# A transformer layer on eight cores: GpSimd's element work goes to VectorE and ScalarE, the residual runs in pairs, and 24 products that nobody reads stand between the output projection's norm and the up projection

## The chip, the cores and the metric

One Trainium2 chip, eight cores, each running the same program on its own streams (two prompt streams' rows and four sample streams' rows a core). The metric is the device time in microseconds of the slowest core. Each core has TensorE (PE, matrix products), VectorE (DVE), ScalarE (ACT), GpSimd (POOL) and SyncE (SP); SP, ACT and POOL also issue transfers, each on a queue of its own.

## The reference

One layer of a streaming encoder, over 16 prompt streams of 2048 rows and 32 sample streams of 16 rows, model width 2048. Cut to what matters:

```python
h = rms_norm(x, g_mix_pre)
q_a, k_a, v_a, q_g, k_g, v_g, r_g, a_lo = split_in_proj(h @ w_in)
o_att = att_fn(q_a, k_a, v_a)                    # chunk-band attention with a bias
o_gla, s_gla = gla(q_g, k_g, v_g, log_a, state)  # gated linear attention
mix = concat([o_att, rms_norm(o_gla, g_gla) * silu(r_g)]) @ w_o
x = x + rms_norm(mix, g_mix_post)                # first residual
gate, val = split(rms_norm(x, g_ffn_pre) @ w_up) # 2 x 5632 columns
y = (silu(causal_conv3(gate)) * val) @ w_down
return x + rms_norm(y, g_ffn_post)               # second residual
```

rms_norm(x, g) is x / sqrt(mean(x^2) + eps) times g.

## The kernel before

A core runs nine tiles one after another (TILES). Tiles 0 to 3 and 8 have 512 rows, tiles 5 to 7 have 384, and tile 4 has 384 prompt rows and 64 sample rows. Activations lie transposed, features on the partitions, so a piece of 128 features is one 128 x nt operand, and 16 pieces make the model width (NKC = 16).

Per tile: the input projection (24 weight slabs of 2048 x 256) with the lanes of attention, linear attention and the tail of the tile before running beside it; the output projection (8 slabs); a norm and the first residual; the up projection (44 slabs, each with 128 gate and 128 value columns); the down projection (24 slabs), beside which the next tile's first norm runs. Lanes are generators; every eighth product of a dense chunk calls tick(), which lets each lane issue a step. A queue of an engine runs in the order in which the program issues.

Slabs: five slots. `next_slab(held)` issues loads ahead and gives the current slab. In tiles 0 to 2 a slab may still come from the fp32 weights, through GpSimd's software queue (it casts), with a lead of three slabs; a slab that has been used is stored once as bf16 (store_pass: the input projection's in tile 0, the others' in tile 0, 1 or 2), and from then on it comes from there through SP's queue. From tile 3 on the lead is four.

The stretch of the change. The output projection's product of a piece ends in `evac_post`: ScalarE squares it (L1176), VectorE scales it into Y (L1177), GpSimd adds the square into acc (L548, L550). `rms_from_acc` sums acc over partitions by one fp32 product with ones (L539, two instructions in the trace) and takes R = exp(-0.5 ln(.)) on ScalarE (L541, L543). Then, piece by piece, VectorE multiplies Y by R (L1201) and adds x (L1203), ScalarE makes the bf16 operand x1b (L1205) and the square (L1208), GpSimd adds it into acc, and TensorE multiplies x1b by the three first up slabs at once, in six PSUM banks (L1214). x1 goes to DRAM after the last piece, from ACT's queue. Then comes the fourth slab's gate half, the second norm, and the loop. A gate half: GpSimd copies two carried columns in (L1230), VectorE multiplies by R (L1231), ScalarE and VectorE do the convolution (L1243, L1246, L1249), GpSimd saves two columns (L1252), ScalarE applies SiLU (L1255), GpSimd multiplies by R (L1256). The value half is multiplied by that one slab later (L1262).

The tail of a tile runs in the next tile's input projection: Y times R on GpSimd (L593), plus x1 on VectorE (L595), x1 coming back in pairs through three slots by SP, y going out from ACT's queue. After the last pair SP reloads the attention's bias into Y's place; VectorE adds the bias to the scores (L665). In the sample tile GpSimd casts the cached keys and values (L876).

In the rows, sb_ and ps name SBUF and PSUM tiles: sb_RW the slab slots, sb_RB Y (and the bias and others), sb_RC x1b, sb_RA x or the activations, sb_RD squares or gates.

## Time and profile before

| | us |
|---|---|
| median of 3 timed runs | 6990.53 (6977.66 to 7268.38) |
| profiled execution | 6956.51 |
| its span, slowest core | 6955.5 |
| TensorE busy | 6128.3 (88%) |
| VectorE, ScalarE, GpSimd busy | 2366.1, 1709.1, 1795.3 |

A group row gives: line, engine, operation, out<-in, shape, count, then busy us and the mean ns of one, then the idle time of that engine just before these instructions and what ended it. A wait row gives: engine, tile and line that waited, what it waited for, then us in total, times and the longest. A timeline row gives: start (us from the span's start), us, engine, line, operation, in square brackets the idle time before it and what ended that; some rows join several instructions (x24). A window row gives: the stretch, its length, busy us and count of PE, PEld, DVE, ACT and POOL, the granted clock of TensorE as a share of full speed, the busy share of the DMA engines, and GB/s. Rows of DMA issues give the count, the size of each and the median us from issue to landing.

### The profile page before, as it was taken

To read this page: it belongs to the slowest core of one execution; us is meant where nothing else is said; L and a number is where in the kernel's file an instruction comes from. 1 tells how busy PE (TensorE), PEld (TensorE's weight loads), DVE (VectorE), ACT (ScalarE), POOL (GpSimd) and SP (SyncE) were. 2 spreads that over 40 slices of the span, in tenths; PEclk is the share of its full clock that TensorE was granted. 3 is DMA by queue.
4 is the path that set the end of the run, shared out by engine and by line. 5 is a ranking of instruction groups with operands and counts; after the bars stand their busy time and mean duration, and the time that the engine had idled before them with its cause. 6 is when DMAs were issued, how large, how long until landed. Compare 5 with 4: busy or idle time off the path is not lost.

```text
span 6955.5 us, 94163 instructions; the slowest of 8 cores (6909.4 to 6955.5 us)
## 1 busy us (share of the span) xinstructions
PE 6128.3 (88%) x33160; PEld 3212.6 (46%) x33160; DVE 2366.1 (34%) x3789; ACT 1709.1 (25%) x2763; POOL 1795.3 (26%) x2494
## 2 busy tenths in 40 slices
...
GB/s 203 216 163 184 200 187 130 194 212 214 188 152 203 213 218 184 148 154 191 159 183 165 154 178 211 146 212 231 185 181 209 243 164 184 231 192 151 145 160 137
DMA packets 214544, 1281.73 MB, mean 184 GB/s; under 512 B 24176, under 2 KB 45440, under 8 KB 86848
## 3 DMA queue, kind: packets, MB, share of 16 engines
...
## 4 chain that ended last, share of the span: by engine, by line
PE 65%; DMA 15%; DVE 8%; ACT 5%; issue 4%; POOL 3%; DVEq 0%; ACTq 0%; SPq 0%; POOLq 0%
PE ps L530 41%; PE ps L1308 13%; DMA sb_RW<-wall 7%; PE ps L1006 5%; DMA sb_xring<-xt 3%; DVE sb_RB L1203 2%; DVE sb_RB L1201 2%; DMA sb_RB<-biasD 2%; ACT sb_RD L1243 1%; PE ps L1162 1%; DMA yt<-sb_RB 1%; POOL sb_RD L1256 1%; DVE sb_RD L1246 1%; PE ps L660 1%; PE ps L636 1%
## 5 line engine op out<-in xcount | busy, mean ns | idle before, releaser
L530 PE MATMUL ps<-sb_RC,sb_RW 128*128 128x512 bf16 (+2 forms) x13824 | 2733.4, 360 | 129.6 <-DVE sb_RA L1262 78.4
L530 PEld LDWEIGHTS ps<-sb_RC,sb_RW 128*128 128x128 bf16 x13824 | 1353.0, 98 | 1510.2 <-issue 192.3
L1308 PE MATMUL ps<-sb_RA,sb_RW 128*128 128x512 bf16 (+2 forms) x6336 | 1272.7, 364 | 70.6 <-DMA sb_RW<-wall 58.9
L530 PE MATMUL ps<-sb_RD,sb_RW 128*128 128x512 bf16 (+2 forms) x4608 | 1042.2, 375 | 176.3 <-ACT sb_RB L1146 64.3
L1308 PEld LDWEIGHTS ps<-sb_RA,sb_RW 128*128 128x128 bf16 x6336 | 625.6, 99 | 720.1 <-issue 128.3
L1256 POOL TENSOR_TENSOR sb_RD<-sb_RD,sb_R 128x512 f32<-128x512 f32 (+2 forms) x396 | 458.9, 1159 | 1258.2 <-ACT sb_RD L1255 1258.2
L530 PEld LDWEIGHTS ps<-sb_RD,sb_RW 128*128 128x128 bf16 x4608 | 452.7, 101 | 636.4 <-issue 289.2
L1177 DVE TENSOR_SCALAR sb_RB<-ps,sb_cols 128x512 f32<-128x512 f32 (+2 forms) x288 | 199.1, 698 | 1279.0 <-PE ps L1308 674.9
L1243 ACT ACTIVATE sb_RD<-sb_RD,sb_convw 128x512 f32<-128x512 f32 (+2 forms) x440 | 322.6, 733 | 1150.3 <-DVE sb_RD L1231 1023.6
L1231 DVE TENSOR_TENSOR sb_RD<-ps,sb_R 128x512 f32<-128x512 f32 (+1 forms) x396 | 250.5, 633 | 968.3 <-PE ps L530 603.4
L1006 PE MATMUL ps<-sb_RW,sb_RD 128*128 128x256 bf16 (+1 forms) x4224 | 498.6, 276 | 26.6 <-DMA sb_RW<-wb 10.8
L1006 PEld LDWEIGHTS ps<-sb_RW,sb_RD 128*128 128x128 bf16 (+1 forms) x4224 | 416.7, 100 | 88.9 <-issue 31.0
L1246 DVE SCALAR_TENSOR_TENSOR sb_RD<-sb_RD,sb_convw 128x512 f32<-128x512 f32 (+2 forms) x440 | 286.7, 652 | 430.8 <-ACT sb_RD L1243 425.9
L550 POOL TENSOR_TENSOR sb_acc<-sb_acc,sb_RD 128x512 f32<-128x512 f32 (+2 forms) x270 | 335.4, 1242 | 348.8 <-ACT sb_RD L1176 249.9
L1255 ACT ACTIVATE sb_RD<-sb_RD 128x512 f32<-128x512 f32 (+2 forms) x396 | 233.1, 589 | 710.1 <-DVE sb_RD L1249 710.0
L1214 PE MATMUL ps<-sb_RC,sb_RW 128*128 128x512 bf16 (+2 forms) x864 | 209.1, 391 | 129.0 <-ACT sb_RC L1205 125.8
L550 POOL TENSOR_TENSOR sb_acc<-sb_acc,sb_RC 128x512 f32<-128x512 f32 (+2 forms) x135 | 157.8, 1169 | 620.9 <-ACT sb_RC L1176 618.5
L1249 DVE SCALAR_TENSOR_TENSOR sb_RD<-sb_RD,sb_convw 128x512 f32<-128x512 f32 (+2 forms) x440 | 286.6, 651 | 47.2 <-DVE sb_RD L1246 1.8
L1176 ACT ACTIVATE sb_RC<-ps 128x512 f32<-128x512 f32 (+2 forms) x144 | 78.4, 553 | 859.2 <-PE ps L1308 853.2
L671 ACT ACTIVATE sb_RB<-ps,sb_cols 128x512 bf16<-128x512 f32 (+2 forms) x296 | 194.0, 664 | 373.3 <-DVE ps L665 372.7
L1262 DVE TENSOR_TENSOR sb_RA<-ps,sb_RD 128x512 bf16<-128x512 f32 (+2 forms) x396 | 250.3, 632 | 14.4 <-PE ps L1308 8.5
L665 DVE TENSOR_TENSOR ps<-ps,sb_RB 128x128 f32<-128x128 f32 (+2 forms) x344 | 145.2, 430 | 306.9 <-PE ps L660 174.9
...
## 6 DMA issues: line engine op xcount, KB each, us to landing
sb_RW<-wb SPq DMA_DIRECT2D x660, 1024.0 KB, 5.6
sb_RW<-wall POOLq DMA_DIRECT2D x168, 1024.0 KB, 16.8
wb<-sb_RW SPq DMA_DIRECT2D x92, 1024.0 KB, 14.3
...
sb_xring<-xt SPq DMA_DIRECT2D x64, 512.0 KB, 11.1
sb_RA<-xt SPq DMA_DIRECT2D x24, 1024.0 KB, 14.6
x1d<-sb_RB ACTq DMA_DIRECT2D x20, 1024.0 KB, 11.0
...
```

The costliest lines, as they stand in the source:

```text
L530: P(lambda: nc.tensor.matmul(ps[:, 0:nt], lhsT=slab[:, kc, c0:c0 + 128], rhs=rhs[:, kc, 0:nt], start=(kc == 0), stop=(kc == NKC - 1)), rd= ...
L550: G(lambda: nc.gpsimd.tensor_tensor(out=acc[:, 0:nt], in0=acc[:, 0:nt], in1=src, op=ALU.add), rd=rd + [B_acc], wr=[B_acc])
L1006: P(lambda: nc.tensor.matmul(ps[0:rows, n * 256:(n + 1) * 256], lhsT=H[:, kc, c0:c0 + rows], rhs=slab[:, kc, :], start=(kc == 0), stop=(kc ...
L1214: P(lambda: nc.tensor.matmul(ps[:, 0:nt], lhsT=slab[:, kc, c * 128:(c + 1) * 128], rhs=x1b[:, kc, :], start=(kc == 0), stop=(kc == NKC - 1 ...
L1231: V(lambda: nc.vector.tensor_tensor(out=gs[:, 2:nm + 2], in0=psg[:, 0:nm], in1=Rb[1][:, 0:nm], op=ALU.mult), rd=[pbg, B_R[1]], wr=[B_gs[s]])
L1243: A(lambda: nc.scalar.activation(out=c_, in_=g2, func=AF.Identity, scale=convw[:, j, 2:3], bias=convw[:, j, 3:4]), rd=[B_gs[s]] + CONST, w ...
L1246: V(lambda: nc.vector.scalar_tensor_tensor(out=c_, in0=g1, scalar=convw[:, j, 1:2], in1=c_, op0=ALU.mult, op1=ALU.add), rd=[B_gs[s], B_cc[ ...
L1249: V(lambda: nc.vector.scalar_tensor_tensor(out=c_, in0=g0, scalar=convw[:, j, 0:1], in1=c_, op0=ALU.mult, op1=ALU.add), rd=[B_gs[s], B_cc[ ...
L1255: A(lambda: nc.scalar.activation(out=sg[:, 0:nt], in_=cc[:, 0:nt], func=AF.Silu), rd=[B_cc[s]], wr=[B_sg[s]])
L1256: G(lambda: nc.gpsimd.tensor_tensor(out=sg[:, 0:nt], in0=sg[:, 0:nt], in1=Rb[1][:, 0:nt], op=ALU.mult), rd=[B_sg[s], B_R[1]], wr=[B_sg[s]])
L1262: V(lambda: nc.vector.tensor_tensor(out=act[:, j, :], in0=psv[:, 0:nt], in1=sg[:, 0:nt], op=ALU.mult), rd=[pbv, B_sg[s]], wr=[B_act[j]])
L1308: P(lambda: nc.tensor.matmul(ps[:, 0:nt], lhsT=slab[:, kc, c * 128:(c + 1) * 128], rhs=act[:, fc, :], start=(fc == 0), stop=(fc == NFC - 1 ...
```

## The change

- `rms_from` takes a list of sums, so the output projection's norm uses acc (pieces 0 to 14) and the last square apart. With `scale` it works on sums that still carry a factor R (the tail, below). A logarithm of one column is issued at the output projection's eighth slab.
- 24 products of a ones matrix with the first up slab are issued into the bank that the norm's product wrote, ahead of the residual. Nobody reads them.
- The residual runs in pairs of pieces: VectorE multiplies, adds and sums the squares 1024 wide; ScalarE squares 1024 wide. TensorE multiplies by three slabs and the gate half of the fourth, seven banks. x1 leaves from GpSimd's queue during the stretch.
- The first two gates are copied out raw before the second norm. The value half is no longer multiplied by R (L1256 is gone): a column's R factors out of the down projection, and the tail's norm takes account of it (Rb[2], three more operations of VectorE).
- The tail: the multiply goes to VectorE, x1 has four slots (three ahead of the sample tile), the bias is 1.0 MB where it was 1.5 and is reloaded after pair 6, y leaves from GpSimd's queue.
- GpSimd's sums of squares (also in evac_post and in the next tile's norm), its casts and multiplies in linear attention and its casts of the cache go to VectorE or ScalarE. What is left on it is transfers and the two-column copies.

The core of the diff, with "..." where lines are left out:

```diff
-        def rms_from_acc(nt, ri, bank):
+        def rms_from(srcs, nt, ri, bank, scale=None):
             ps, pb = bank
-            P(lambda: nc.tensor.matmul(ps[:, 0:nt], lhsT=onesf[:, :], rhs=acc[:, 0:nt], start=True, stop=True),
-              rd=[B_acc] + CONST, wr=[pb])
...
+            for n, (ap, bufs) in enumerate(srcs):
+                P(lambda: nc.tensor.matmul(ps[:, 0:nt], lhsT=onesf[:, :], rhs=ap, start=(n == 0), stop=(n == len(srcs) - 1)),
+                  rd=bufs + CONST, wr=[pb])
...
+                if m2 == 7:
+                    A(lambda: nc.scalar.activation(out=warm[:, 0:1], in_=epsT[:, 1:2], func=AF.Ln), rd=CONST, wr=[B_warm])
...
-            rms_from_acc(nt, 0, allb.get())
+            rms_from([(acc[:, 0:nt], [B_acc]), (dsq[1][:, 0:nt], [B_dsq[1]])], nt, 0, allb.get())
...
-            ups = [next_slab(u) for u in range(n_first_up)]
-            banks = [allb.get() for _ in range(2 * n_first_up)]
-            for kc in range(NKC):
-                ym = Yv[:, kc * nt:(kc + 1) * nt]
-                V(lambda: nc.vector.tensor_tensor(out=ym, in0=ym, in1=Rb[0][:, 0:nt], op=ALU.mult),
-                  rd=[B_R[0], B_Y[kc]], wr=[B_Y[kc]])
...
-                acc_add(kc == 0, sq[:, 0:nt], nt, [bsq])
...
+            ups = [next_slab(u) for u in range(n_first_up + 1)]
+            cols_up = [(u, c) for u in range(n_first_up) for c in range(2)] + [(n_first_up, 0)]
+            banks = [allb.get() for _ in cols_up]
+            norm_bank = allb.get()
+            idle = ups[0][0][:, 0:2, :].rearrange("p k n -> p (k n)")
+            for _ in range(24):
+                P(lambda: nc.tensor.matmul(norm_bank[0][:, 0:nt], lhsT=onesb[:, :], rhs=idle[:, 0:nt], start=True, stop=True),
+                  rd=[ups[0][1]] + CONST, wr=[norm_bank[1]])
...
+            for pr in range(8):
+                k0 = 2 * pr
+                ym = two(Yv[:, k0 * nt:(k0 + 2) * nt])
+                by = B_Y[k0:k0 + 2]
+                V(lambda: nc.vector.tensor_tensor(out=ym, in0=ym, in1=Rb[0][:, 0:nt].unsqueeze(1).to_broadcast([128, 2, nt]),
+                                                  op=ALU.mult), rd=[B_R[0]] + by, wr=by)
...
+                if pr % 2 == 1:
+                    g = pr // 2
+                    K.dma(K.pool, c_x1[g], x1d[ti % 2][:, 4 * g * nt:4 * (g + 1) * nt], Yv[:, 4 * g * nt:4 * (g + 1) * nt],
+                          rd=B_Y[4 * g:4 * g + 4], wr=[B_x1d[ti % 2][g]])
...
-                G(lambda: nc.gpsimd.tensor_tensor(out=sg[:, 0:nt], in0=sg[:, 0:nt], in1=Rb[1][:, 0:nt], op=ALU.mult),
-                  rd=[B_sg[s], B_R[1]], wr=[B_sg[s]])
...
-            slab, sbuf = next_slab()
-            j = n_first_up
-            nxt_g = fm_chunk(slab, sbuf, 0, x1b, B_x1b, nt, allb.get())
-            rms_from_acc(nt, 1, allb.get())
+            for u in range(2):
+                gate_raw(u, banks[2 * u])
+            nxt_v = allb.get()
+            rms_from([(accw[:, 0:nt], [B_accw]), (accw[:, nt:2 * nt], [B_accw])], nt, 2, norm_bank)
+            fm_chunk(ups[n_first_up][0], ups[n_first_up][1], 128, x1b, B_x1b, nt, nxt_v)
...
-                G(lambda: nc.gpsimd.tensor_tensor(out=ym, in0=ym, in1=Rb[0][:, 0:nt], op=ALU.mult),
+                V(lambda: nc.vector.tensor_tensor(out=ym, in0=ym, in1=Rb[0][:, 0:nt], op=ALU.mult),
                   rd=[B_R[0], B_Y[m]], wr=[B_Y[m]])
...
-                    if pr == 7 and ti + 1 < len(TILES):
-                        inherit([B_bias], B_Y[0:8])
-                        K.dma(K.sp, c_bias, RB[:, 0:3072], biasD[:, :], rd=[B_biasD], wr=[B_bias])
+                    if pr == 6 and ti + 1 < len(TILES):
+                        inherit([B_bias], B_Y[0:5])
+                        K.dma(K.sp, c_bias, RB[:, 0:2048], biasD[:, :], rd=[B_biasD], wr=[B_bias])
...
-                    G(lambda: nc.gpsimd.tensor_copy(out=kTr[:, 2 * i:2 * i + 2, 512:1024],
-                                                    in_=so.rearrange("p (a k) -> p a k", a=2)), rd=[bso], wr=[B_kTs])
+                    copy_av(kTr[:, 2 * i:2 * i + 2, 512:1024], so.rearrange("p (a k) -> p a k", a=2), [bso], [B_kTs])
```

How the order of instructions moves, at two places. TensorE, tile 0, from the output projection to the loop of the up projection; before:

```order
L1162 MATMUL ps<-sb_RC,sb_RW 128x512 x32
L530 MATMUL ps<-sb_RC,sb_RW 128x512 x224
L539 MATMUL ps<-sb_acc,sb_onesf 128x512
L1214 MATMUL ps<-sb_RC,sb_RW 128x512 x96
L530 MATMUL ps<-sb_RC,sb_RW 128x512 x16
L539 MATMUL ps<-sb_acc,sb_onesf 128x512
L530 MATMUL ps<-sb_RC,sb_RW 128x512 x1296
```

and of the change:

```order
L1174 MATMUL ps<-sb_RC,sb_RW 128x512 x32
L533 MATMUL ps<-sb_RC,sb_RW 128x512 x224
L544 MATMUL ps<-sb_acc,sb_onesf 128x512
L544 MATMUL ps<-sb_RD,sb_onesf 128x512
L1222 MATMUL ps<-sb_RW,sb_onesb 128x512 x24
L1260 MATMUL ps<-sb_RC,sb_RW 128x512 x112
L544 MATMUL ps<-sb_RA,sb_onesf 128x512 x2
L533 MATMUL ps<-sb_RC,sb_RW 128x512 x1296
```

The fourth slab's gate half has moved into the residual's products (96 to 112), the 24 products stand behind the norm's, and each norm has two.

GpSimd's queue, tile 0, from the residual to the loop (sb_carry holds the carried columns); before:

```order
L548 COPY sb_acc<-sb_RD 128x512
L550 TENSOR_TENSOR sb_acc<-sb_acc,sb_RD 128x512 x15
L179 DMA sb_RW<-wall 128x4096 x3
L1230 COPY sb_RD<-sb_carry 128x2
L1252 COPY sb_carry<-sb_RD 128x2
L1256 TENSOR_TENSOR sb_RD<-sb_RD,sb_R 128x512
```

and of the change:

```order
L179 DMA sb_RW<-wall 128x4096 x36
L179 DMA x1d<-sb_RB 128x2048 x4
L1292 COPY sb_RD<-sb_carry 128x2
L1314 COPY sb_carry<-sb_RD 128x2
L1292 COPY sb_RD<-sb_carry 128x2
L1314 COPY sb_carry<-sb_RD 128x2
L1292 COPY sb_RD<-sb_carry 128x2
L1314 COPY sb_carry<-sb_RD 128x2
L1292 COPY sb_RD<-sb_carry 128x2
L1314 COPY sb_carry<-sb_RD 128x2
L179 DMA sb_RW<-wall 128x4096 x4
```

The sums and the multiply have left the queue, the stores of x1 have come into it, and the loads that stood ahead of the four chains' column copies (three) now stand behind them (four).

## Rows read from the trace of the kernel before

**Rows 1.** The page's head: span of the slowest core.
```profile
span 6955.5 us, 94163 instructions; the slowest of 8 cores (6909.4 to 6955.5 us)
```
**Rows 2.** Groups of TensorE's instructions by line: busy, mean ns | idle before.
```profile
L1214 PE MATMUL ps<-sb_RC,sb_RW 128*128 128x512 bf16 (+2 forms) x864 | 209.1, 391 | 129.0 <-ACT sb_RC L1205 125.8 <-DMA sb_RW<-wall 3.0
...
L826 PE MATMUL ps<-sb_RB,sb_onesf 128*128 128x512 f32 (+2 forms) x72 | 37.7, 607 | 33.1 <-POOL sb_RB L821 26.5 <-DVE ps L665 3.3 <-ACT sb_RB L671 3.1
...
L1355 PE MATMUL ps<-sb_R,sb_onesf 128*128 128x512 f32 (+2 forms) x16 | 11.7, 826 | 38.9 <-POOL sb_R L1348 38.9
```
**Rows 3.** Waits, whole span: us in total, times, longest.
```profile
PE ps L530 <- DVE sb_RA L1262: 78.4, 42, 9.4
...
DVE ps L665 <- DMA sb_RB<-biasD: 67.6, 7, 10.6
...
PE ps L1308 <- DMA sb_RW<-wall: 58.9, 17, 11.2
```
**Rows 4.** Timeline of TensorE in tile 2: start, us, instruction, idle before.
```profile
2063.97 1.10 PE L539 MATMUL ps<-sb_acc,sb_onesf 128*128 128x512 f32 x2 [2.63 <-POOL sb_acc L550]
2070.64 8.24 PE L1214 MATMUL ps<-sb_RC,sb_RW 128*128 128x512 bf16 x24 [5.58 <-ACT sb_RC L1205]
...
2105.31 3.62 PE L530 MATMUL ps<-sb_RC,sb_RW 128*128 128x512 bf16 x16
...
2122.53 2.72 PE L530 MATMUL ps<-sb_RC,sb_RW 128*128 128x512 bf16 x6 [6.61 <-DVE sb_RA L1262]
```
**Rows 5.** Windows, O to sixth slab: tiles 2 and 5, sum of nine.
```profile
2061.30:2129.50 68.20, 41.57 (x154) 15.68 (x154) 41.63 (x44) 29.98 (x45) 29.40 (x27) 0.87 0.50 160
...
4488.90:4545.00 56.10, 34.12 (x152) 16.53 (x152) 32.70 (x44) 25.39 (x45) 21.03 (x26) 0.82 0.40 150
...
sum 579.90, PE 345.62 PEld 142.95 DVE 346.94 ACT 255.35 POOL 236.84; mean PE 38.40 PEld 15.88 DVE 38.55 ACT 28.37 POOL 26.32
```
**Rows 6.** Timeline of ScalarE at the first norm of tile 2.
```profile
2065.15 1.28 ACT L541 ACT_TABLE_LOAD   x1 [3.01 <-PE ps L539]
...
2067.22 0.63 ACT L543 ACTIVATE sb_R<-sb_R 128x512 f32<-128x512 f32 x1
```
**Rows 7.** Timeline of VectorE and GpSimd in tile 2's residual.
```profile
2072.52 0.68 DVE L1201 TENSOR_TENSOR sb_RB<-sb_RB,sb_R 128x512 f32<-128x512 f32 x1
2073.30 1.57 DVE L1203 TENSOR_TENSOR sb_RB<-sb_RB,sb_RA 128x512 f32<-128x512 f32 x1
...
2072.52 3.48 POOL L550 TENSOR_TENSOR sb_acc<-sb_acc,sb_RD 128x512 f32<-128x512 f32 x2 [0.47 <-ACT sb_RD L1208]
```
**Rows 8.** Timeline of VectorE at the first two gates of tile 2.
```profile
2111.46 0.69 DVE L1231 TENSOR_TENSOR sb_RD<-ps,sb_R 128x512 f32<-128x512 f32 x1 [8.40 <-ACT sb_R L543]
...
2118.47 0.69 DVE L1231 TENSOR_TENSOR sb_RD<-ps,sb_R 128x512 f32<-128x512 f32 x1 [3.70 <-POOL sb_RD L1230]
```
**Rows 9.** DMA issues: count, KB each, median us to landing.
```profile
sb_RW<-wall POOLq DMA_DIRECT2D x168, 1024.0 KB, 16.8
```
**Rows 10.** Timeline of VectorE and TensorE in tile 3's input projection.
```profile
2632.00 1.29 DVE L595 TENSOR_TENSOR sb_RB<-sb_RB,sb_RC 128x512 f32<-128x512 f32 x2 [7.46 <-DMA sb_RC<-x1d]
...
2641.96 3.57 PE L530 MATMUL ps<-sb_RD,sb_RW 128*128 128x512 bf16 x8 [12.29 <-ACT sb_xring L1024]
```
**Rows 11.** Window at that place.
```profile
2620.00:2650.00 30.00, 17.71 (x105) 10.47 (x103) 7.41 (x14) 5.78 (x12) 0.00 (x0) 0.77 0.97 362
```
**Rows 12.** Window: tile 4's input projection.
```profile
3376.70:3723.00 346.30, 229.20 (x1591) 139.58 (x1590) 99.46 (x231) 68.66 (x136) 73.10 (x75) 0.83 0.47 161
```
**Rows 13.** Timeline of GpSimd and TensorE in tile 4's input projection.
```profile
3418.25 1.04 POOL L876 CAST sb_kTr<-sb_xring 128x1024 bf16<-128x1024 f32 x1 [12.28 <-DMA sb_xring<-ck]
...
3437.01 5.20 PE L530 MATMUL ps<-sb_RD,sb_RW 128*128 128x448 bf16 x14 [20.72 <-DVE sb_RA L525]
```
**Rows 14.** What the up projection's products of tile 4 waited for: us, times.
```profile
  DVE sb_RA L1262: 36.7, 35
```
**Rows 15.** The page's groups: GpSimd's multiplies by R.
```profile
L1256 POOL TENSOR_TENSOR sb_RD<-sb_RD,sb_R 128x512 f32<-128x512 f32 (+2 forms) x396 | 458.9, 1159 | 1258.2 <-ACT sb_RD L1255 1258.2
```

More of the change, by code:

```diff
@@ L232, in att_units @@
         assert col <= 4
-        idx = [{4: 0, 0: 1, 1: 2}.get(d) for d in dl]
+        idx = [{4: 9, 0: 0, 1: 1}.get(d) for d in dl]
         runs, p = [], 0
@@ L304, in build_program @@
         acc = sb("acc", [128, 512], F32)
-        Rb = [sb(f"R{i}", [128, 512], F32) for i in range(2)]
+        Rb = [sb(f"R{i}", [128, 512], F32) for i in range(3)]
         cols = sb("cols", [128, 78], F32)
@@ L577, in build_program, with x1_slots @@
         B_x1d = [[Buf(f"x1d{p}_{g}") for g in range(4)] for p in range(2)]
+        def x1_slots(ti):
+            return 3 if ti + 1 < len(TILES) and TILES[ti + 1][3] else 4
         def load_x1(ti, pr):
             nt = nt_of(TILES[ti])
-            sl = pr % 3
+            sl = pr % x1_slots(ti)
+            if sl == 3:
+                inherit(B_x1r[6:8], B_csq + B_x1r[6:8])
             K.dma(K.sp, c_x1r[sl], RC[:, 1024 * sl:1024 * sl + 2 * nt], x1d[ti % 2][:, 2 * pr * nt:2 * (pr + 1) * nt],
@@ L1044, in kg_chunk @@
                   rd=[pb, B_Ei[h]], wr=[B_Ei[h]])
-                G(lambda: nc.gpsimd.tensor_copy(out=ktT[:, h, 0:nt], in_=Ei[:, h, 0:nt]), rd=[B_Ei[h]], wr=[B_ktT[h]])
+                A(lambda: nc.scalar.copy(out=ktT[:, h, 0:nt], in_=Ei[:, h, 0:nt]), rd=[B_Ei[h]], wr=[B_ktT[h]])
                 V(lambda: nc.vector.tensor_tensor(out=k2T[:, h, 0:nm].rearrange("p (c t) -> p c t", c=nb),
```

177 lines of the change are left out of this document (108 added, 69 removed).

## Prediction

> **What bounds the kernel now.** I read the head of the page first: the slowest core spans 6955.5 us [rows 1]; its TensorE is busy 88% of that (the table), so the time can fall only where TensorE stands still or runs at half clock. The groups of TensorE's instructions say where: the 96 products of the first up slabs wait 125.8 us for ScalarE's copies, two small products wait 38.9 and 26.5 us for GpSimd [rows 2]. The view of waits adds three more: products waiting for VectorE's value multiply (78.4 us), the down projection waiting for slabs that GpSimd's queue brings (58.9 us), and VectorE's bias add waiting for the reload of the bias, 67.6 us in 7 of the 8 tiles that reload it [rows 3]. These are the sites that the diff touches, so the question is what each wait is worth and what ends last when it has gone.
>
> **Term 1, from the end of the output projection (O) to the sixth up slab.** In tile 2 the last output product ends at 2061.34 (2063.97 less 2.63). Then come a gap of 2.63 until GpSimd's last add, the norm's product, a gap of 5.58, and the residual stretch until 2105.31 [rows 4], 44.0 us after O. The nine such stretches, O to the start of the sixth slab, sum to 579.9 us with 345.6 us of TensorE; tile 2's is 68.2 us at a clock of 0.87, of which 0.13 x 68.2 = 8.9 us is lost clock [rows 5].
>
> After the change, for a tile 512 wide:
> - The last square need not be added first: two products of 0.55 us each (1.10 for two, [rows 4]) follow ScalarE's square at once, about O+1.7. The table load of 1.28 us that stands ahead of the logarithm goes to the eighth output slab; logarithm (0.8 until 2067.22) and exponential (0.63) stay [rows 6]. R is ready at O+3.3 where it was at O+6.5 (2067.22 + 0.63 - 2061.34).
> - The 24 products write the bank that the logarithm reads, so they begin at O+2.6. One product costs 0.22 us (3.62/16, [rows 4]): 5.3 us, to O+7.9. The first residual pair needs one multiply, one add and one copy: O+6.6. So the new products push the useful ones back by 1.3 us at most in the first pair, if nothing else bounds the stretch.
> - What else bounds it is VectorE. One 512-wide operation takes 0.68 us alone and 1.57 us while GpSimd adds [rows 7]; GpSimd's adds are gone. A 1024-wide one was never run on this data: it lies between 0.69 (no more than one) and 1.37 (two); I take 1.2, nearer to two. Eight pairs of multiply and add and six sums ahead of the last: 22 x 1.2 = 26.4, so the last pair is ready at O+29.7, its copies (0.72 each) at O+30.4 and O+31.1, and the last 14 products end at about O+33.
> - TensorE alone: O+7.9 and 112 x 0.22 = 24.6 give O+32.5. Both limits agree, so the 24 products are nearly free in the sum: 9 x 5.3 = 47 us of work of which I charge nothing. If VectorE's operations take 0.69, TensorE is the bound and the 24 products cost up to 5 us a tile; if 1.37, VectorE ends 4 us later. Both are in the range.
> - The second norm's sum is complete at about O+34 and its R 2.5 us later (two products and 1.4 of ScalarE), while TensorE does the value half of the fourth slab. Before, the first gate multiply began at 2111.46 and the second stood 3.70 us for GpSimd's carry copy, queued behind GpSimd's multiply by R [rows 8]; the first value multiply, behind both, freed the bank for the fifth slab only at 2122.53, 11.1 us after the first gate's and after a gap of 6.61 [rows 4]. After, that chain is 3.7 shorter, 7.4 us, so the first value is out at 34 + 2.5 + 7.4 = O+44. The fifth slab's gate half needs no bank of this chain (its gate was copied out raw) and is done by then; its value half takes 16 x 0.22 = 3.5. The sixth slab starts at O+48.
>
> That saves 20.2 us in tiles 3 and 8 and, by the same working at three quarters of the width, 18 in tiles 5 to 7 (56.1 [rows 5] to 38) and 18 in tile 4, whose evacuations come in more pieces: 112 us. Tiles 1 and 2 lose most of it: the sixth slab still comes from the fp32 weights, and its load on GpSimd's queue now stands behind the carry copies of four chains, where it used to go out at the end of the residual. It leaves at about O+47, when the sixth slab could start, and needs 9 (my estimate for idle DMA engines, half the median) to 17 us (16.8 is the median, [rows 9]), so 8 us each remain. In tile 0 the fifth slab too stands there; I take 4. Sum 132, **take 130**, bounds 95 and 150.
>
> **Term 2, the tail inside the next input projection.** In tile 3 VectorE stands 7.46 us for x1, TensorE 12.29 us for a copy that stands behind VectorE's adds, and the bias leaves only after the last pair [rows 10]. The change gives a fourth slot (SyncE no longer waits for the add just made), issues the bias one pair earlier and makes it 1.0 MB where it was 1.5. VectorE's wait for the bias is 67.6 us in seven tiles [rows 3], with gaps such as the 12.29 ahead of it about 90; the clock lost in and behind them I estimate at a quarter more, 114 in all. But the DMA engines are 0.97 busy there [rows 11], and the bytes fall by a few per cent only: **75**, bounds 35 and 114.
>
> **Term 3, the down projection.** The 38.9 us [rows 2] go if VectorE's adds are on time: VectorE is idle there most of the time. The 58.9 us of slab waits [rows 3] end only if GpSimd's 459 us of multiplies [rows 15] were what made its loads late; half. **45**, bounds 10 and 66.
>
> **Term 4, tile 4.** Its input projection takes 346.3 us with a clock of 0.83 [rows 12]. GpSimd's cast stands 12.28 us for the cache, the tail's multiply stands behind it, and TensorE 20.72 us behind that [rows 13]. After, ScalarE and VectorE cast and the multiply is VectorE's: the chain is shorter, but a cast that waits now blocks an engine that also empties banks. 40, between 0 and 80. The up projection's 35 small waits for the value multiply, 36.7 us [rows 14], lose GpSimd's link: 28. **68**, bounds 0 and 108.
>
> **Term 5**, linear attention: the 26.5 us [rows 2] and a little clock: **20**, 0 to 40. The last tail has three more VectorE operations in front: **-2**. What else moves to VectorE I cost at nothing: GpSimd's groups on these lines hold a good 500 us, VectorE is idle in 66% of the span, and an add of 0.68 us beside a pair of slab halves of 3.5 us each is hidden by TensorE; where it isn't, at the residual, it is counted above.
>
> **Sum:** 130 + 75 + 45 + 68 + 20 - 2 = 336. The profiled execution took 6956.5 us (span and 1 us), 0.5% under the median of the runs shown. 6956.5 - 336 = 6620; times 1.005, **6650**. All lower bounds together give 6850, all upper ones 6510.
>
> **Rivals.** *The waits form again* (0.20): casts that wait for the cache block ScalarE and VectorE, x1 and bias still come late at the same DMA load, slabs of tiles 0 to 2 are late by 17 us. For it: the DMA engines' load, the POOL order above. Terms 2 to 4 at their lower bounds, term 1 at 110: 155 us or so, 6800.
>
> *Everything goes* (0.12): terms near the upper bounds, about 6540. Against it: tile 0 is bound by its loads whatever the engines do.
>
> *The 24 products don't do what they stand for*: they can only begin when the bank and the first slab are there, and the clock falls anyway. Then the first 24 useful products take the 8.24 us of before [rows 4] where 24 x 0.22 are 5.3: 3 us, nine times, 27 us: 6680. That lies in my forecast's own spread and I give it no case of its own.
>
> *Slower* (0.03): GpSimd's software queue. It brings 185 slabs (168 of 1 MB, [rows 9], the rest narrower) with a lead of three slabs, 3 x 7.0 = 21 us, against 16.8 to landing: 4 us of slack. The change puts the x1 and y stores and their waits into that queue. Each us beyond the slack costs up to 185 us: at 1.8 us in the mean my 336 are eaten, at 2.6 us the kernel is over 2% slower, 7130 and more. Against it: GpSimd loses all its long operations [rows 15], and only 20 stores enter the queue in those tiles. The Trainium skill, "SBUF — State Buffer", section "SBUF: two separate sides", speaks for this rival: descriptors of a DMA issued from GpSimd's queue are written by GpSimd, and starve while VectorE holds the port pair that the two share, for instance in an fp32 tensor_copy. The same section names an operation with two SBUF inputs as one that contends with GpSimd reads, and the rows at 0.68 and 1.57 agree with that; no run here shows a starved descriptor.
>
> *No change* (0.05): two or three of these at once, without the queue's collapse.
>
> **How the numbers follow.** Forecast 0.60 (6560 to 6750), waits again 0.20 (6750 to 6850), everything 0.12 (6510 to 6560), same 0.05, slower 0.03. 2% of the median is 140 us, about what a measurement of this kernel can tell from no change. Faster: 0.60 + 0.20 + 0.12 = 0.92. The range leaves out the lower edge of the third case, a third of the second and the last two: **6520 to 6810**.
>
> **What would show it.** Right: the stretch from O to the sixth slab near 48 us in tile 3 and 60 in tile 2, no table load between the norm's product and the logarithm, VectorE's wide operations at 1.2 us, the clock row of that stretch at 1.0, no wait of L665's bias add over 3 us. Wrong, term by term: wide operations above 1.4 us (VectorE is the bound); the gap of the fifth or sixth slab in tiles 0 to 2 over 20 us; TensorE gaps in tile 4's input projection still 20 us; products of tiles 0 to 2 waiting for the fp32 slabs more than before (the slower rival). The forecast as a whole falls if the tail's gaps stay, since terms 2 and 4 hold 143 of the 336.

## The result and the profile after

The changed kernel takes 6716 us (the runs shown: 6711 to 6717) and its ratio to the kernel before is 0.961, 95% interval 0.959 to 0.964: 3.9% faster, where 6650 us had been forecast, a ratio of 0.951. The profiled execution fell from a span of 6955.5 us to 6714.9 us, 241 us. In some runs the cores of a die showed a lower granted clock; rows and stage times of such a run are those of its other cores.

Page of the kernel after, head and busy times:

```profile
span 6714.9 us, 91958 instructions; the slowest of 8 cores (6661.3 to 6714.9 us)
...
PE 6102.4 (91%) x33070; PEld 3235.3 (48%) x33412; DVE 2672.6 (40%) x4680; ACT 1740.5 (26%) x2772; POOL 314.4 (5%) x1160
```

GpSimd's 1795.3 us have become 314.4 and VectorE has 306 us more. To see where the 241 us came from, I cut every core's span at the first product of each stage (input projection, output projection, up, down) and took means over the eight cores, which removes most of what differs from core to core:

| stage | before | after | change | forecast |
|---|---|---|---|---|
| input projection, tiles 1 to 3 and 5 to 8 | 1571.9 | 1524.7 | -47 | -95 (terms 2 and 5) |
| input projection, tile 4 | 346.2 | 320.0 | -26 | -40 (term 4) |
| output and up, tiles 3 and 5 to 8 | 1704.9 | 1619.5 | -85 | -94 (term 1) |
| output and up, tile 4 | 385.5 | 336.1 | -49 | -46 (terms 1, 4) |
| output and up, tiles 0 to 2 | 1207.3 | 1204.2 | -3 | -20 (term 1) |
| down projection | 1411.2 | 1384.3 | -27 | -45 (term 3) |

**The stretch of the change.** Timeline of TensorE in tile 2 after; it answers [rows 4]:

```profile
2052.88 1.02 PE L544 MATMUL ps<-sb_acc,sb_onesf 128*128 128x512 f32 x2
2054.00 1.10 PE L544 MATMUL ps<-sb_RD,sb_onesf 128*128 128x512 f32 x2
2056.02 5.34 PE L1222 MATMUL ps<-sb_RW,sb_onesb 128*128 128x512 bf16 x23 [0.93 <-ACT sb_R L548]
2061.20 18.29 PE L1260 MATMUL ps<-sb_RC,sb_RW 128*128 128x512 bf16 x82
...
2086.48 1.89 PE L544 MATMUL ps<-sb_RA,sb_onesf 128*128 128x512 f32 x4
2088.21 7.07 PE L533 MATMUL ps<-sb_RC,sb_RW 128*128 128x512 bf16 x31
2098.53 5.19 PE L533 MATMUL ps<-sb_RC,sb_RW 128*128 128x512 bf16 x16 [3.25 <-DVE sb_RA L1322]
2112.15 13.19 PE L533 MATMUL ps<-sb_RC,sb_RW 128*128 128x512 bf16 x52 [8.43 <-DMA sb_RW<-wall]
```

With O at 2052.9 the 24 products begin at O+3.1 (forecast 2.6), the useful ones at O+8.3 (7.9), the second sum at O+33.6 (34). The fifth slab's value half waits until O+45.6 (44) and the sixth slab would follow at about O+51 (48); here it stands 8.43 us more for the fp32 slab. ScalarE and VectorE in the same tile, for [rows 6] and [rows 7]:

```profile
2046.96 1.28 ACT L1203 ACT_TABLE_LOAD   x1
...
2055.19 0.69 ACT L548 ACTIVATE sb_R<-ps,sb_epsT 128x512 f32<-128x512 f32 x1 [1.34 <-PE ps L544]
```

```profile
2059.24 1.22 DVE L1237 TENSOR_TENSOR sb_RB<-sb_RB,sb_R 128x1024 f32<-128x1024 f32 x1
2060.56 1.23 DVE L1239 TENSOR_TENSOR sb_RB<-sb_RB,sb_RA 128x1024 f32<-128x1024 f32 x1
```

The table load now stands ahead of the norm. A VectorE operation 1024 wide takes 1.22 us, where I had taken 1.2. The windows from O to the sixth slab, of tiles 0, 2 and 5 and the sum of nine after:

```profile
360.84:444.82 83.98, 48.43 (x189) 19.97 (x192) 40.15 (x43) 30.32 (x41) 7.00 (x20) 0.78 0.55 125
...
2053.05:2112.15 59.10, 45.40 (x188) 19.12 (x192) 40.82 (x43) 30.96 (x42) 5.60 (x17) 0.94 0.50 158
...
4348.60:4389.88 41.28, 35.04 (x193) 18.96 (x192) 28.19 (x36) 23.48 (x39) 3.42 (x13) 0.96 0.56 204
...
sum 489.14, PE 379.83 PEld 174.05 DVE 313.54 ACT 247.72 POOL 40.52; mean PE 42.20 PEld 19.34 DVE 34.84 ACT 27.52 POOL 4.50
```

The windows of [rows 5] turned out to end too early: I had set their ends as if the fifth slab ran at full clock, and the weight loads counted in them (154, where 165 come before the sixth slab) show it. With the ends at the sixth slab's first product, the same view of the kernel before gives

```profile
2061.34:2131.99 70.65, 44.02 (x164) 16.76 (x165) 42.57 (x46) 30.80 (x46) 29.96 (x29) 0.88 0.48 156
...
sum 597.77, PE 363.35 PEld 151.69 DVE 353.52 ACT 259.45 POOL 243.54; mean PE 40.37 PEld 16.85 DVE 39.28 ACT 28.83 POOL 27.06
```

so the stretches lost 108.6 us, and tile 0's grew, from 74.95 to 83.98 us. Tile 0's last output product ends at 360.84; GpSimd issues the next fp32 slabs at O+64.5, and the fifth slab's products begin 11.1 us later:

```profile
425.31 2.26 POOL L179 DMA_DIRECT2D sb_RW<-wall  x4 [0.41 <-issue]
```

```profile
436.44 15.45 PE L533 MATMUL ps<-sb_RC,sb_RW 128*128 128x512 bf16 x62 [22.94 <-DMA sb_RW<-wall]
```

**Waits after**, whole span, for [rows 2] and [rows 3]:

```profile
PE ps L533 <- ACT sb_RB L1158: 65.9, 26, 3.6
...
ACT sb_RB L685 <- DMA yt<-sb_RB: 54.6, 6, 10.8
...
PE ps L673 <- ACT sb_RB L685: 46.2, 18, 16.1
...
PE ps L1368 <- DMA sb_RW<-wall: 37.2, 14, 7.2
```

VectorE's wait for the bias (67.6 us) is gone from the list of this core; on cores 0, 2 and 6 of the same execution 4.1 to 13.5 us of it are left. In its place ScalarE's exponential (L685) waits 54.6 us for the store of y. The first of these rows was there before, under its old line number, and as long:

```profile
PE ps L530 <- ACT sb_RB L1146: 64.3, 27, 3.4
```

The product of the next tile's norm waits 35.4 us in all where it waited 38.9, but not in the same tiles. First tiles 0 to 2, before and after, then tiles 5 to 7, before and after:

```profile
PE ps L1355 <- POOL sb_R L1348: 15.1, 3, 6.3
PE ps L1415 <- DVE sb_R L1408: 25.7, 3, 11.8
```

```profile
PE ps L1355 <- POOL sb_R L1348: 23.8, 3, 13.3
PE ps L1415 <- DVE sb_R L1408: 9.7, 3, 4.1
```

And two thirds of the 26.5 us that term 5 was to win stood in tile 4, nearly all in a single wait; this is the kernel before, in that tile's input projection:

```profile
PE ps L826 <- POOL sb_RB L821: 17.8, 2, 17.5
```

### The profile page after: what moved, and what is told of

The parts are those of the page before. It is cut to its first block, busy times and chain, and to the rows that moved or that the text cites. A ratio compares the mean times of both kernels' runs of the same rounds, so it can differ in the third digit from the quotient of the medians.

```text
span 6714.9 us, 91958 instructions; the slowest of 8 cores (6661.3 to 6714.9 us)
## 1 busy us (share of the span) xinstructions
PE 6102.4 (91%) x33070; PEld 3235.3 (48%) x33412; DVE 2672.6 (40%) x4680; ACT 1740.5 (26%) x2772; POOL 314.4 (5%) x1160
## 4 chain that ended last, share of the span: by engine, by line
PE 72%; DMA 15%; DVE 6%; ACT 3%; issue 3%; SPq 0%; DVEq 0%; POOL 0%; ACTq 0%; POOLq 0%
PE ps L533 47%; PE ps L1368 12%; DMA sb_RW<-wall 6%; PE ps L1018 6%; DMA sb_xring<-xt 5%; DMA wb<-sb_RW 2%; PE ps L1260 1%; PE ps L1174 1%; PE ps L644 1%; DVE sb_RB L1237 1%; PE ps L649 1%; PE ps L673 1%; DMA yt<-sb_RB 1%; DMA sb_xring<-cv 1%; DMA sb_RC<-x1d 1%
## 5 line engine op out<-in xcount | busy, mean ns | idle before, releaser
L533 PE MATMUL ps<-sb_RC,sb_RW 128*128 128x512 bf16 (+2 forms) x13530 | 2689.6, 360 | 105.7 <-DMA sb_RW<-wall 51.5
L533 PEld LDWEIGHTS ps<-sb_RC,sb_RW 128*128 128x128 bf16 x13680 | 1340.5, 98 | 1456.1 <-issue 147.9
L1368 PE MATMUL ps<-sb_RA,sb_RW 128*128 128x512 bf16 (+2 forms) x6266 | 1258.3, 362 | 54.9 <-DMA sb_RW<-wall 37.2
L533 PE MATMUL ps<-sb_RD,sb_RW 128*128 128x512 bf16 (+2 forms) x4528 | 1018.7, 372 | 138.0 <-ACT sb_RB L1158 65.9
L1305 ACT ACTIVATE sb_RD<-sb_RD,sb_convw 128x512 f32<-128x512 f32 (+2 forms) x440 | 322.4, 733 | 1111.1 <-DVE sb_RD L1295 1036.3
L685 ACT ACTIVATE sb_RB<-ps,sb_cols 128x512 bf16<-128x512 f32 (+2 forms) x296 | 194.2, 664 | 367.3 <-DVE ps L678 310.6
L1260 PE MATMUL ps<-sb_RC,sb_RW 128*128 128x512 bf16 (+2 forms) x998 | 206.7, 364 | 27.7 <-DMA sb_RW<-wall 19.4
L1314 POOL COPY sb_carry<-sb_RD 128x2 f32<-128x2 f32 x396 | 73.0, 184 | 2089.0 <-DVE sb_RD L1295 1869.7
L678 DVE TENSOR_TENSOR ps<-ps,sb_RB 128x128 f32<-128x128 f32 (+1 forms) x312 | 116.3, 377 | 133.6 <-PE ps L673 80.5
L1260 PEld LDWEIGHTS ps<-sb_RC,sb_RW 128*128 128x128 bf16 x1008 | 97.8, 99 | 135.1 <-issue 44.8
L659 DVE TENSOR_TENSOR sb_RC<-ps,sb_RB 128x512 bf16<-128x512 f32 (+1 forms) x72 | 45.5, 632 | 294.3 <-PE ps L1018 109.6
## 6 DMA issues: line engine op xcount, KB each, us to landing
sb_RA<-xt SPq DMA_DIRECT2D x24, 1024.0 KB, 14.7
```

Of the source, the lines that this page charges most:

```text
L533: P(lambda: nc.tensor.matmul(ps[:, 0:nt], lhsT=slab[:, kc, c0:c0 + 128], rhs=rhs[:, kc, 0:nt], start=(kc == 0), stop=(kc == NKC - 1)), rd= ...
L685: A(lambda: nc.scalar.activation(out=pT[sl][:, 0:w * 128], in_=ps[:, 0:w * 128], func=AF.Exp, scale=ATT_SCALE, bias=cbias[:, h:h + 1]), rd ...
L1260: P(lambda: nc.tensor.matmul(ps[:, 0:nt], lhsT=slab[:, kc, c * 128:(c + 1) * 128], rhs=x1b[:, kc, :], start=(kc == 0), stop=(kc == NKC - 1 ...
L1305: A(lambda: nc.scalar.activation(out=c_, in_=g2, func=AF.Identity, scale=convw[:, j, 2:3], bias=convw[:, j, 3:4]), rd=[B_gs[s]] + CONST, w ...
L1368: P(lambda: nc.tensor.matmul(ps[:, 0:nt], lhsT=slab[:, kc, c * 128:(c + 1) * 128], rhs=act[:, fc, :], start=(fc == 0), stop=(fc == NFC - 1 ...
```

## The experiments

Stage times are means over eight cores, as above. The control is the changed kernel, run again.

> The changed kernel itself, so that the runs beside it have their measure on the same chip: about 6716 us, a ratio of 0.961 to the kernel before.

6683 to 6781 us, ratio 0.966 (0.954 to 0.978). The stages sum to 6612.8 us a core, the first execution's to 6632; so two profiles of one kernel differ by 20 us here, and only stage differences that lie in one place and are larger are read.

**1. Are the 24 products worth anything?**

```diff
-            for _ in range(24):
+            for _ in range(0):
```

> The changed kernel without the 24 products; nothing else changes and nothing that is read is left out. Theory 1 (VectorE paces the residual stretch at 3.66 us a pair, TensorE needs 3.03 us a pair warm): the useful products start about 1.7 us earlier, run at half clock for their first 10 us, fall behind by some 4 us and have caught up when the stretch ends; the stretch ends within 1 us of the control in every tile and the whole time is within 10 us of it, either way. Theory 2 (the 24 products keep the clock up and that is worth time): the stretch ends 3 us later in each of nine tiles, 27 us in all. Theory 3 (they are in the way): the stretch ends 1.7 us earlier in each tile, 15 us less.

6701 and 6771 us, inside the control's spread. Tile 3 of the same core, the control above, the kernel without the products below:

```profile
2803.87 5.34 PE L1222 MATMUL ps<-sb_RW,sb_onesb 128*128 128x512 bf16 x24 [0.93 <-ACT sb_R L548]
2809.04 18.29 PE L1260 MATMUL ps<-sb_RC,sb_RW 128*128 128x512 bf16 x84
...
2834.32 1.89 PE L544 MATMUL ps<-sb_RA,sb_onesf 128*128 128x512 f32 x4
```

```profile
2796.10 1.10 PE L544 MATMUL ps<-sb_RD,sb_onesf 128*128 128x512 f32 x2
2802.39 22.77 PE L1260 MATMUL ps<-sb_RC,sb_RW 128*128 128x512 bf16 x98 [5.20 <-ACT sb_RC L1244]
...
2828.58 1.89 PE L544 MATMUL ps<-sb_RA,sb_onesf 128*128 128x512 f32 x4
```

O is 2800.7 in one and 2795.0 in the other: the useful products begin at O+8.3 and O+7.4, the second sum at O+33.6 in both. Without the 24 products the granted clock of the stretch is 0.90 where it is 0.97, and that costs nothing, since VectorE paces the stretch. The nine stretches on this core:

```profile
2800.89:2851.39 50.50, 45.44 (x194) 19.13 (x193) 36.01 (x36) 28.62 (x39) 3.55 (x13) 0.97 0.48 188
...
sum 477.14, PE 380.57 PEld 174.16 DVE 313.00 ACT 248.14 POOL 40.92; mean PE 42.29 PEld 19.35 DVE 34.78 ACT 27.57 POOL 4.55
```

```profile
2795.15:2846.88 51.73, 42.80 (x168) 17.48 (x168) 36.77 (x38) 28.88 (x39) 3.55 (x13) 0.90 0.46 183
...
sum 475.17, PE 346.49 PEld 156.43 DVE 313.55 ACT 247.79 POOL 40.68; mean PE 38.50 PEld 17.38 DVE 34.84 ACT 27.53 POOL 4.52
```

477.1 with, 475.2 without; in tiles 2 to 8 alone (tiles 0 and 1 wait most for fp32 slabs) 334.7 and 334.9. Theory 1 holds: they keep the clock up and move no end. The other side of that claim is that more of them must show:

```diff
-            for _ in range(24):
+            for _ in range(48):
```

> The changed kernel with 48 products that nobody reads instead of 24. Theory 1 (24 are hidden because VectorE paces the residual stretch, and 48 are more than it hides): 24 more products take 5.2 us, TensorE then starts at 13.5 us after the output projection and needs 24.3 more, 37.8 where it was 33.6; 4 us in five tiles of 512, 3 in the others, about 30 us in all. Theory 2 (TensorE has room for them too): within 8 us of the changed kernel.

6720 to 6732 us, ratio 0.964 (0.962 to 0.966). The output and up stages sum to 3178.6 us against the control's 3152.3: 26 us more, some 4.4 each in tiles 2, 3 and 8 and 2 in a tile of 384; tile 1, which waits for fp32 slabs, shows none. In tile 3 the 48 products end at O+13.5, the useful ones run without a gap, and the second sum comes at O+37.7:

```profile
2808.64 10.52 PE L1222 MATMUL ps<-sb_RW,sb_onesb 128*128 128x512 bf16 x48 [0.93 <-ACT sb_R L548]
2819.00 24.34 PE L1260 MATMUL ps<-sb_RC,sb_RW 128*128 128x512 bf16 x112
```

So the cover is 24 products wide, within a few.

**2. What did the residual gain from?**

```diff
-                V(lambda: nc.vector.tensor_tensor(out=accw, in0=accw, in1=sq[:, 0:2 * nt], op=ALU.add),
+                G(lambda: nc.gpsimd.tensor_tensor(out=accw, in0=accw, in1=sq[:, 0:2 * nt], op=ALU.add),
```

> The changed kernel with the seven sums of squares of the residual back on GpSimd, 1024 wide. Theory 1 (what the residual gained came from GpSimd no longer holding back VectorE's operations with two inputs in SBUF): VectorE's multiplies and adds take 2 us and more where a sum runs, the stretch grows from 33.6 us to about 42 us in a tile of 512, some 75 us in all, 6790 us. Theory 2 (it came from the doubled width and from TensorE no longer waiting on single pieces): VectorE has 29% less to do, TensorE paces the stretch, and the time stays within 15 us of the control.

6743 to 6748 us, ratio 0.969 (0.966 to 0.972). VectorE in tile 3, before a sum of GpSimd begins and beside it, and that sum:

```profile
2819.32 1.22 DVE L1237 TENSOR_TENSOR sb_RB<-sb_RB,sb_R 128x1024 f32<-128x1024 f32 x1
2820.64 3.20 DVE L1239 TENSOR_TENSOR sb_RB<-sb_RB,sb_RA 128x1024 f32<-128x1024 f32 x1
2823.76 3.38 DVE L1237 TENSOR_TENSOR sb_RB<-sb_RB,sb_R 128x1024 f32<-128x1024 f32 x1
```

```profile
2819.39 3.36 POOL L1230 TENSOR_TENSOR sb_RA<-sb_RA,sb_RD 128x1024 f32<-128x1024 f32 x1 [1.27 <-ACT sb_RD L1250]
```

Moving seven sums off VectorE makes the up stage longer: 320 us against 311.5 in tiles 3 and 8, 243 against 237.6 in tiles 5 to 7, 49 us in all with the output stages. It is theory 1, at two thirds of its size: in tiles 0 and 1 the fp32 slabs hide most of it. The 49 us are less than half of the 108.6 that the stretches lost; what the doubled width, the table load and the fourth gate half gave, each by itself, was not run.

**3. The up projection of tiles 0 to 2.**

```diff
-            ups = [next_slab(u) for u in range(n_first_up + 1)]
+            mixed = ti < MIXED
+            ups = [next_slab(max(u - 1, 0) if mixed else u) for u in range(n_first_up + 1)]
...
+            fifth = next_slab(0 if mixed else 1)
             for u in range(2):
                 gate_raw(u, banks[2 * u])
...
-                slab, sbuf = next_slab()
+                slab, sbuf = fifth if j == n_first_up + 1 else next_slab()
```

The first version called next_slab() without the reduced lead.

> The changed kernel with the loads of the fifth to eighth up slab issued ahead of the first four gate chains, and in tiles 0 to 2 the fifth slab's already at the start of the residual. Theory 1 (in tiles 0 to 2 the up projection starts late because these loads stand on GpSimd's queue behind the carried columns' copies): the waits of 22.9 us in tile 0 and 8.4 us in tile 2 before the fifth and sixth slab fall below 5 us; together with tile 1 about 30 us less, 6685 us. Theory 2 (the loads are late because the DMA engines are full in tile 0, whatever the order): tile 0 keeps 15 us or more of its wait and only about 10 us go, 6705 us.

From tile 3 on it put the ninth slab over the fourth one's value half, so those products aren't the layer's, and in tile 3 that value half stood 10 to 12 us. Tiles 0 to 2 can be read: up stages of 324.2, 320.8 and 311.7 us, against 345.5, 330.5 and 322.4 in the control (means over cores 0 to 3).

> As the run with the early loads, with one load fewer ahead from tile 3 on, where the lead is four slabs: there the first run had put the ninth slab over the fourth's value half, which lost 8 us a tile. Theory 1 (in tiles 0 to 2 these loads stood behind the carried columns' copies): the up stage keeps the 326, 323 and 312 us that the first run had in tiles 0 to 2 (control 345, 333 and 323) and returns to the control's 311.7 us in tiles 3 and 8 and 237.6 in tiles 5 to 7: 40 us less than the changed kernel in all. Theory 2 (the wait only moves, to the next slabs from the fp32 weights): the up stages of tiles 0 to 2 are shorter but their down stages longer by as much, under 15 us in all.

6653 to 6683 us, ratio 0.956 (0.952 to 0.961). What holds the load in the changed kernel is this (GpSimd, tile 2):

```profile
2103.05 0.18 POOL L1314 COPY sb_carry<-sb_RD 128x2 f32<-128x2 f32 x1 [3.57 <-DVE sb_RD L1295]
2103.64 1.16 POOL L179 DMA_DIRECT2D sb_RW<-wall  x2 [0.41 <-PE ps L533]
```

The load leaves at O+50.7, behind the fourth chain's copy of 0.18 us. With the early loads the output and up stages of tiles 0 to 2 fall from 1197.7 to 1153.5 us, 44 us; tiles 3 to 8 keep the control's times and the down stages too (1377 both). Theory 1. The interval of its ratio overlaps the control's, so it is these stages, and not the whole time, that show it. The input projections came out 12 us longer in this profile, in several tiles by 1 to 3 us, which I don't explain.

**4. Who waits in the first part of the input projection?**

```diff
-                    if pr == 6 and ti + 1 < len(TILES):
+                    if pr == 5 and ti + 1 < len(TILES):
```

> The changed kernel with the bias reloaded after pair 5 of the tail instead of pair 6, 3.5 us earlier. Theory 1 (the gaps left in the first part of the input projections are the bias's own landing): the gap before the seventh slab, 3 to 7 us a tile, falls by 3.5 us at most, some 15 to 25 us in seven tiles. Theory 2 (the DMA engines are full there, so the bias's 1.0 MB only takes the place of x1 or of a slab): the time stays within 5 us of the changed kernel, and VectorE's adds wait longer for x1.

6688 us. The input projections take 2081.1 us against 2083.7, and ScalarE's wait for y's store is unchanged (core 4; the control has 53.8 us there):

```profile
ACT sb_RB L685 <- DMA yt<-sb_RB: 54.5, 6, 10.8
```

The bias was no longer what ended last. The eight probability buffers lie over pieces 6 to 9 of y (8 to 13 in tiles of 384) and waited for the stores of pieces 4 to 12, so for the last of four stores.

```diff
-                    inherit(B_pT, B_Y[4:13])
+                    ntp = nt_of(TILES[ti - 1])
+                    for i in range(NPT):
+                        lo, hi = (12288 + 1024 * i) // (4 * ntp), (12288 + 1024 * (i + 1) - 1) // (4 * ntp)
+                        inherit([B_pT[i]], B_Y[lo:hi + 1])
```

> The changed kernel, in which each of the eight buffers of attention probabilities waits only for the stores of the pieces of y that it lies over, instead of all of them for pieces 4 to 12, among which the last group stored. Theory 1 (the bias's wait of 67.6 us has been replaced by ScalarE's wait for the store of y, 54.6 us in six tiles): that wait falls below 15 us and the input projections of tiles 1 to 3 and 5 to 8 lose 2 to 5 us each, 15 to 35 us in all. Theory 2 (the bias and x1 land as late as y leaves): VectorE's wait for the bias comes back in its place, and the time stays within 5 us.

6677 to 6683 us, ratio 0.958 (0.955 to 0.960). On core 4 the wait for y is gone, VectorE waits 10.3 us for the bias, and TensorE's wait for the exponential is half of what it was:

```profile
PE ps L673 <- ACT sb_RB L685: 23.1, 13, 14.5
...
DVE ps L678 <- DMA sb_RB<-biasD: 10.3, 2, 5.2
```

Five of the seven input projections lose 4 to 5 us each, 25 us in all; in tiles 3 and 8 nothing goes. Their gap before the seventh slab, 7.4 us in tile 3, stands behind ScalarE's copies for the stores of new keys and values, and that one was not taken apart.

**5. Tile 4's casts.**

```diff
-                    copy_av(kTr[:, 2 * i:2 * i + 2, 512:1024], so.rearrange("p (a k) -> p a k", a=2), [bso], [B_kTs])
+                    G(lambda: nc.gpsimd.tensor_copy(out=kTr[:, 2 * i:2 * i + 2, 512:1024], in_=so.rearrange("p (a k) -> p a k", a=2)), rd=[bso], wr=[B_kTs])
```

(and the values' cast likewise)

> The changed kernel with the casts of the cache in tile 4 back on GpSimd; the tail's multiply stays on VectorE. Theory 1 (a cast that waits for the cache, 16.5 us the longest, holds up the bank evacuations behind it on ScalarE and VectorE): the input projection of tile 4 falls from 319 us to below 300. Theory 2 (the cache's landing bounds that stage, whoever casts): it stays within 6 us of 319.

6665 to 6669 us, ratio 0.956 (0.954 to 0.958). Tile 4's input projection falls from 318.7 to 276.8 us. Window on one core, the changed kernel and this one:

```profile
3326.60:3642.20 315.60, 225.50 (x1591) 138.55 (x1591) 120.87 (x290) 88.02 (x156) 2.13 (x4) 0.86 0.51 175
```

```profile
3306.30:3582.90 276.60, 215.96 (x1591) 135.49 (x1591) 115.91 (x274) 70.56 (x140) 36.66 (x36) 0.90 0.60 200
```

The mechanism, in the changed kernel: ScalarE stands for the cached values twice in a row, VectorE's evacuation of a bank stands behind ScalarE's, and TensorE behind VectorE.

```profile
3394.78 1.04 ACT L527 CAST sb_vr<-sb_xring 128x1024 bf16<-128x1024 f32 x1 [16.50 <-DMA sb_xring<-cv]
3403.12 1.04 ACT L527 CAST sb_vr<-sb_xring 128x1024 bf16<-128x1024 f32 x1 [7.29 <-DMA sb_xring<-cv]
```

```profile
3404.97 0.75 DVE L528 CAST sb_vr<-ps 128x256 bf16<-128x256 f32 x2 [11.06 <-ACT sb_vr L527]
3405.64 0.41 DVE L1031 COPY sb_R<-ps 64x256 f32<-64x256 f32 x1
```

```profile
3406.30 3.02 PE L533 MATMUL ps<-sb_RD,sb_RW 128*128 128x448 bf16 x8 [17.48 <-DVE sb_R L1031]
```

The casts' own time doesn't explain the 42 us: with them on GpSimd ScalarE is busy 17.5 us less in the window and VectorE 5.

**6. The small sums, and GpSimd's queue.**

```diff
-                        V(lambda: nc.vector.tensor_tensor(out=acc2[:, 0:nt], in0=acc2[:, 0:nt], in1=src, op=ALU.add),
+                        G(lambda: nc.gpsimd.tensor_tensor(out=acc2[:, 0:nt], in0=acc2[:, 0:nt], in1=src, op=ALU.add),
...
-            V(lambda: nc.vector.tensor_tensor(out=sqa[:, 0:nt], in0=sqa[:, 0:nt], in1=sqb[:, 0:nt], op=ALU.add),
+            G(lambda: nc.gpsimd.tensor_tensor(out=sqa[:, 0:nt], in0=sqa[:, 0:nt], in1=sqb[:, 0:nt], op=ALU.add),
```

> The changed kernel with two of the moved sums back on GpSimd: those of the next tile's norm, beside the down projection, and that of the two squares in linear attention. Theory 1 (moving them brought what I had forecast for them, 38.9 us and 20 us): 40 to 60 us more than the changed kernel. Theory 2 (they had only stood last in a chain whose link before them is as late: the loads of x for the norm, ScalarE's exponentials for the attention): within 10 us of it, and the product of the norm still waits 35 to 39 us in all.

6714 and 6724 us. The down stages take 1401.4 us against 1376.8, the input projections 2081.1 against 2083.7. So neither theory as a whole: the norm's sums were worth 25 us, 13 in tiles 5 to 7 and 11 in tiles 0 to 2, and the sum in linear attention nothing. In tiles 5 to 7 it is theory 1: the norm's product waits 14.6 us a core with the sums on GpSimd and 4.9 in the control. In tiles 0 to 2 it waits 16.1 us with the sums on GpSimd and 29.4 in the control, where x arrives late (in the changed kernel ScalarE stands 169.5 us for it ahead of its squares); there the down projection's wait for fp32 slabs pays, 46.4 us a core against 29.6. On GpSimd the sums stand in the queue that issues those loads; that this is what made them late was not shown by itself.

```diff
-                    K.dma(K.pool, c_x1[g], x1d[ti % 2]
+                    K.dma(K.act, c_x1[g], x1d[ti % 2]
...
-                        K.dma(K.pool, c_y[g], yt[ti]
+                        K.dma(K.act, c_y[g], yt[ti]
```

> The changed kernel with the stores of x1 and y issued from ScalarE's queue as before. Theory 1 (GpSimd's queue has room): products wait for slabs from the fp32 weights as long as in the changed kernel, 120 us in all within 20, and the time stays within 10 us. Theory 2 (the stores and what they wait for hold back the slabs behind them): those waits fall by 40 us or more and the time with them.

6692 to 6695 us, ratio 0.961 (0.958 to 0.963). On core 4 the three waits of products for fp32 slabs sum to 85.0 us, in the control to 90.9; all of TensorE's waits for them are 102 us a core in the mean, in the control 99: theory 1. The queue has room for the stores.

**7. Together:** the early loads, the finer waits and the casts on GpSimd.

> The early loads of the second version, the finer waits of the probabilities' buffers and the casts on GpSimd together. If the three add up: 30 us from the first, 15 to 35 from the second, 20 from the third, so 65 to 85 us less than the changed kernel, about 6640 us or less; if they share one limit (the DMA engines in the first part of the input projections), 35 to 45.

6584 and 6598 us, ratio 0.945 (0.942 to 0.948). The stages sum to 6511.9 us against the control's 6612.8: 101 us, the sum of the three parts (44 + 25 + 42 less what differs from profile to profile), and more than the 65 to 85 expected. This kernel is 1.7% faster than the changed one.

## Why the prediction was right and wrong

**The step that failed** is that of terms 2 and 5, for the seven input projections: 95 us forecast, 47 measured. It took the length of waits that the change removes as time that the stage gets back, and put at nothing what those same buffers and products wait for next. Terms 1 and 3 were off in tiles 0 to 2, and term 4 in the price of moving the casts. The details follow, term by term.

**Term 1 was right in its mechanism and nearly in its sizes.** The stretch's marks came within 0.6 us up to the second sum, the two limits that should agree agree (VectorE's pace and TensorE's 112 products behind 24), and the 24 products are free, as charged; experiment 1 shows it from both sides, and with it that the 27 us of the rival on these products are not there. In tiles 3 and 5 to 8 the output and up stages gave 85 of 94 us. What is missing is the end of the step on the second norm: the fifth slab's value half waits for its bank until O+45.6 instead of O+44, and then runs its 16 products in 5.19 us where I had counted 3.5, at a granted clock of 0.69 behind a gap of 3.25 us. That 85 came so near to 94 is in part luck: in these five tiles the windows of [rows 5] ended 9 us too early in all, the stretches end 17 us later than forecast, and the two errors offset each other.

**In tiles 0 to 2 the step on the load was mis-sized.** The prediction named the queue order and its cost, but set the issue too early: I kept 20 us of gains and 3 came. "It leaves at about O+47" is near in tile 2 (O+50.7, and the slab is there 8.5 us later, where I had 9 to 17), but in tile 0 it leaves at O+64.5, since the residual's own products wait 11 us for fp32 slabs first; tile 0's sixth slab starts at O+84, not O+68. The early loads give 44 us back, so the order was most of the cause.

**Term 2 failed, by naming the wait and not what is late next.** 67.6 us of bias waits vanished and 54.6 us of waits for y's store stood behind them, for a buffer that shares Y's place. The stores' landing was in no step of the sum. The finer waits add 25 of the missing 48. Of the rest this is known: the 75 were worked out from VectorE's waits, not from TensorE's. TensorE's own gaps in these stages were 190 us a core before and 154 in the control, and 74 us of them, before as after, stand behind the SiLU of linear attention's gates (L1146, now L1158). Which part of that could have gone was not run.

**Term 5 failed**: with the sum back on GpSimd the input projections are as short as in the control (2081.1 us against 2083.7). 17.8 of its 26.5 us stood in tile 4, which term 4 had already priced. The product behind it still has 22.8 us of gaps (33.1 in [rows 2]), most of them now for ScalarE's exponentials.

**Term 4 was a gain and a loss, and the loss had no price of its own.** The up projection of tile 4 gave 31 where 28 were forecast. For the input projection the risk was named (a cast that waits blocks an engine that empties banks) and 40 forecast all the same; 26 came, and experiment 5 shows 69 with the casts left where they were. Moving them cost 42 us.

**Term 3**: 27 of 45 us, between its bounds. In tiles 5 to 7, with 14 of the 27, the step was right: VectorE's adds are on time and the norm's product waits 9.7 us where it waited 23.8. In tiles 0 to 2 it was wrong: that wait grew from 15.1 to 25.7 us. Ahead of the adds ScalarE stands for x itself, 165 us before and 170 after, so adds that are on time don't help; why the wait grew was not shown. What the fp32 slabs' shorter wait gave (34.5 us a core where it was 51.8) went into it (30.1 where it was 14.7), and 4 us came. 8 came in tile 4, where the first products no longer wait for the value multiply (5.5 us a core).

**The rivals.** "The waits form again" is what happened in part, at its places but not in its size: terms 2 to 5 gave 131 of the 208 us that I had put on them, term 1 106 of 130. The slower rival's condition, a software queue held up by the stores, is refuted by the stores on ScalarE's queue. Its sign did appear, for another reason: TensorE waits 112 us a core for fp32 slabs where it waited 82, and the order behind the column copies is the cause that experiment 3 shows. The section of the Trainium skill that spoke for this rival, "SBUF — State Buffer", "SBUF: two separate sides", has a VectorE operation with two SBUF inputs contend with a GpSimd operation that reads SBUF; experiment 2 agrees (1.22 us against 3.20). On descriptors that starve no run here decides: beside x1's stores VectorE runs operations of two inputs, not the fp32 tensor_copy that the section names, and each store's issue takes 0.53 or 0.54 us there.

**The signs.** Right: no table load behind the norm's product, wide operations at 1.22 us, tile 2's stretch at 59.1 us (60). Nearly: tile 3's at 51.75 (48), the clock of the stretch at 0.93 to 0.96 in tiles 2 to 8 (1.0). Wrong: the bias add still waits up to 7.6 us on other cores, tile 4's input projection has a gap of 17.48 us (20 was the mark), tile 0's fifth slab one of 22.94.

The sum forecast 336 us from one core's profile and the stages gave 238. The range held the time. One sum of the prediction is off: a gain of 155 us, with the half per cent that the forecast adds, gives 6835 us and not 6800; it stays in that case's bounds.
